# Two transformer blocks on one core: from the seventeenth weight piece on, GpSimd makes the rounded copy as well as the difference

## What was changed

The first sixteen pieces stay as they were. For every later piece GpSimd waits for the raw piece and for the product of piece i - 3, copies the raw piece to `w_hi` and then subtracts as before. All calls of `casts` beyond those pieces go from ScalarE's program; what else ScalarE does keeps its order. TensorE and the loading queue wait for the signal of whichever engine made the half.

```diff
+    FIRST = 16
+
     def early(i):
-        return i < 16 and i % 2 == 1
+        return i < FIRST and i % 2 == 1
+
+    def upper(i):
+        return weight_hi_s[i] if i < FIRST else weight_hi[i]
+
+    def lower(i):
+        return weight_lo_v[i] if early(i) else weight_lo[i]
...
-            while n_cast[0] < min(number[name, idx] + NHALF, len(pieces)):
+            while n_cast[0] < min(number[name, idx] + NHALF, FIRST):
...
-                    casts(*key)
...
     def gpsimd_program():
         for i in range(len(pieces)):
-            if early(i):
-                continue
             size, q = piece_size(i), i % NHALF
-            pool.wait_ge(*weight_hi[i])
-            G.tensor_tensor(w_lo[q][:, 0:size], raw[i % NRAW][:, 0:size], f32(w_hi[q][:, 0:size]), ALU.subtract
-                            ).then_inc(*weight_lo.tick(i))
+            if i >= FIRST:
+                pool.wait_ge(*raw_in[i % NRAW][i])
+                pool.wait_ge(*product_done[pieces[i - NHALF]])
+                G.tensor_copy(w_hi[q][:, 0:size], raw[i % NRAW][:, 0:size]).then_inc(*weight_hi.tick(i))
+            if not early(i):
+                pool.wait_ge(*upper(i))
+                G.tensor_tensor(w_lo[q][:, 0:size], raw[i % NRAW][:, 0:size], f32(w_hi[q][:, 0:size]), ALU.subtract
+                                ).then_inc(*weight_lo.tick(i))
```

More of the change, by code:

```diff
@@ L353, in build @@
     stuck, scanned, squeezed = signal("stuck"), signal("scanned"), signal("squeezed")
-    weight_hi = signal("weight_hi")
+    weight_hi_s = signal("weight_hi_by_scalar")
     hi_made, evacuated, activated = signal("hi_made"), signal("evacuated"), signal("activated")
@@ L364, in build @@
     softened, copied, combined = signal("softened"), signal("copied"), signal("combined")
-    weight_lo = signal("weight_lo")
+    weight_hi, weight_lo = signal("weight_hi"), signal("weight_lo")
     banks = Banks(known, signals)
@@ L506, in piece @@
             q = i % NHALF
-            pe.wait_ge(*weight_hi[i])
-            pe.wait_ge(*(weight_lo_v if early(i) else weight_lo)[i])
+            pe.wait_ge(*upper(i))
+            pe.wait_ge(*lower(i))
             return (w_hi[q][:, 0:kt * n].rearrange("p (k n) -> p k n", n=n),
@@ L982, in casts @@
                     act.wait_ge(*product_done[pieces[i - NHALF]])
-                S.copy(w_hi[i % NHALF][:, 0:size], raw[i % NRAW][:, 0:size]).then_inc(*weight_hi.tick(i))
+                S.copy(w_hi[i % NHALF][:, 0:size], raw[i % NRAW][:, 0:size]).then_inc(*weight_hi_s.tick(i))
         def square(what, k, src, width):
@@ L1068, in gated_sums @@
         def gated_sums(name, base, part, width, what=None):
+            if not what:
+                return
             for m in range(KD):
[L1071 to L1075, removed]
+                act.wait_ge(*added[down_piece(name, base, part, m) if part is not None else (name, m)])
+                square(what, m, xall[:, m, 0:width], width)
         def exponents(u, sink=None):
@@ L1135, in scalar_program @@
         for t in range(4):
-            casts("in_ab", 12 + t)
-            casts("in_ab", 16 + t)
             act.wait_ge(*product_done["in_ab", 16 + t])
@@ L1143, in scalar_program @@
         for t in range(4):
-            casts("in_ab", 4 + t)
             act.wait_ge(*product_done["in_ab", 4 + t])
@@ L1150, in scalar_program @@
             steps(mod_work)
-            casts("in_ab", 8 + t)
             steps(mod_work)
@@ L1156, in scalar_program @@
                          ).then_inc(*centred.tick(("conv_a", t)))
-            casts("in_ab", t)
             act.wait_ge(*gated["ya", t])
@@ L1202, in scalar_program @@
         round_modulated("mix1", 1, 0, SEG_BOTH)
-        casts("v", 0)
-        casts("v", 1)
         for b in range(6):
@@ L1209, in scalar_program @@
         for p, i in enumerate(ROPE_ORDER):
-            casts("qk", i)
             act.wait_ge(*product_done["qk", i])
@@ L1283, in scalar_program @@
         for m in range(8):
-            casts("sbqk", m)
             act.wait_ge(*product_done["sbqk", m])
@@ L1288, in scalar_program @@
                          ).then_inc(*evacuated.tick(("sbqk", m), bank=("sbqk", m)))
-        for g in range(4):
-            casts("sbv", g)
         act.wait_ge(*x_stored["all"])
@@ L1339, in scalar_program @@
             S.copy(sb_hi[:, i, :], ps(("sbo", i))).then_inc(*hi_made.tick(("sb", i)))
-        casts("dtg", 0)
         for c in range(NBLK):
@@ L1360, in scan_between @@
             for half in range(2):
-                for g in range(4):
-                    casts("z", half * 4 + g)
                 act.wait_ge(*product_done["z", half * 4 + 3])
@@ L1373, in scan_between @@
                 S.dma_start(pos, dram[f"cmp_pos_{which}"]).then_inc(*pos_in.tick(which, by=16))
-                casts("nk", which)
                 act.wait_ge(*product_done["nk", which])
@@ L1405, in scan_between @@
             for m in (2, 3):
-                casts("nk", m)
                 act.wait_ge(*product_done["nk", m])
@@ L1409, in scan_between @@
                 yield
-            for g in range(2):
-                casts("nv", g)
             act.wait_ge(*product_done["nv", 1])
@@ L1416, in scan_between @@
             for m in range(4):
-                casts("nq", m)
                 act.wait_ge(*product_done["nq", m])
@@ L1488, in merge @@
             q = merge_no[m, n]
-            casts("gate", 8 * n + m)
             act.wait_ge(*product_done["gate", 8 * n + m])
@@ L1495, in merge @@
             yield
-            casts(BRANCH[n], m)
             yield
@@ L1545, in scalar_program @@
         for m in range(KD):
-            casts("out2", m)
             act.wait_ge(*product_done["out2", m])
@@ L1590, in subs @@
                     size, q = piece_size(i), i % NHALF
-                    dve.wait_ge(*weight_hi[i])
+                    dve.wait_ge(*upper(i))
                     V.tensor_tensor(w_lo[q][:, 0:size], raw[i % NRAW][:, 0:size], f32(w_hi[q][:, 0:size]),
@@ L2286, in sync_program @@
             if i >= NRAW:
-                sp.wait_ge(*weight_hi[i - NRAW])
-                sp.wait_ge(*(weight_lo_v if early(i - NRAW) else weight_lo)[i - NRAW])
+                sp.wait_ge(*upper(i - NRAW))
+                sp.wait_ge(*lower(i - NRAW))
             nc.sync.dma_start(raw[i % NRAW][:, 0:piece_size(i)], dram[name][idx]
```

## What the kernel has to compute

```python
# first block (two layers): mods = silu(cond) @ w_mod + b_mod          # 48 pieces of weights a layer
#   layer 0: in_ab projection, gated short convolution (3 taps) and
#            gated long convolution (31 taps), out_ab; then ffn
#   layer 1: qk, v, windowed attention with context, o; then ffn
def second_block(x, ...):
    h = rms_norm(x, pre_mix_norm)
    z, xbc, dt_raw, sb_qkv, nsa_q, nsa_kv, nsa_gate, merge_gate = split(h @ w_in)
    y_ssm, y_sb, y_nsa = ssm_mixer(...), stick_breaking_attention(...), nsa_attention(...)
    x = x + rms_norm((gated sum of y @ w_br) @ w_out, post_mix_norm)
    h = rms_norm(x, pre_ffn_norm)
    u = causal_dwconv(h @ ffn_w_up, ...)
    return x + rms_norm((gelu(gate) * val) @ ffn_w_down, post_ffn_norm)
```

## Where the time went without the edit

| | |
|---|---|
| time, median of 3 | 3276.66 us |
| profiled execution | 3283.69 us, span 3282.2 us |
| TensorE | 2914.3 us busy, 89% |
| VectorE | 1353.4 us, 41% |
| ScalarE | 1130.7 us, 34%; 456.5 us of it the 451 casts at L983 |
| GpSimd | 1047.5 us, 32%; 1047.2 us of it the 443 subtractions at L2279 |
| granted TensorE clock, mean | 0.91 of full speed |

### Its profile

The page is one execution under the profiler, slowest core; times in us unless marked ns, Lnnn a source line. Parts: engine busy times, 40 slices in busy tenths (PEclk is TensorE's granted clock), DMA queues, the critical chain, the costliest instruction groups (busy, mean ns, idle before and its releaser), DMA issues.

```text
span 3282.2 us, 32850 instructions
## 1 busy us (share of the span) xinstructions
PE 2914.3 (89%) x13140; PEld 2285.8 (70%) x13140; DVE 1353.4 (41%) x2067; ACT 1130.7 (34%) x1726; POOL 1047.5 (32%) x447
## 2 busy tenths in 40 slices
PE   5887889999999788998999979997788999879996
PEld 3776668888888765445888857786655478768885
DVE  5898243313323445563323342532445531252324
ACT  4212423313323314443423334642234332343422
POOL 3334514424333222102444333231111134324442
PEclk7988789999999897898999989987768999989998
DMA  5222312212222211101223222122100023312221
GB/s 190 71 77 77 116 45 92 95 65 98 89 71 81 65 65 58 39 1 52 94 99 98 87 98 78 47 72 67 39 32 30 20 65 100 119 65 96 97 97 64
DMA packets 72280, 246.73 MB, mean 75 GB/s; under 512 B 8128, under 2 KB 8768, under 8 KB 72128
## 3 DMA queue, kind: packets, MB, share of 16 engines
q1 hardware_dynamic: 64944, 228.78, 21.2%
q10 hardware_dynamic: 7184, 15.84, 1.4%
HBM read 240.40 MB, written 4.19 MB: 75 GB/s over the span
## 4 chain that ended last, share of the span: by engine, by line
PE 72%; DVE 17%; ACT 6%; issue 2%; DMA 2%; POOL 1%; ACTq 0%; DVEq 0%; SPq 0%
PE psum L530 19%; PE psum L532 19%; PE psum L531 19%; DVE conv L1818 5%; PE psum L619 3%; PE psum L607 2%; ACT scores L1088 1%; DVE scratch L1682 1%; DVE small L1734 1%; PE psum L569 1%; DVE rstd L1609 1%; PE psum L547 1%; PE psum L548 1%; PE psum L549 1%; PE psum L570 1%
## 5 line engine op out<-in xcount | busy, mean ns | idle before, releaser
L2279 POOL TENSOR_TENSOR w_lo<-w_raw,w_hi 128x1024 fp32r<-128x1024 f32 (+2 forms) x443 | 1047.2, 2370 | 2200.3 <-ACT w_hi L983 2199.9
L530 PE MATMUL psum<-h_hi,w_hi 128*128 128x512 f32 (+1 forms) x2272 | 856.0, 377 | 60.8 <-DVE h_lo L1626 31.4
L531 PE MATMUL psum<-h_lo,w_hi 128*128 128x512 f32 (+1 forms) x2272 | 844.1, 372 | 0.0
L532 PE MATMUL psum<-h_hi,w_lo 128*128 128x512 f32 (+1 forms) x2272 | 842.8, 371 | 0.0
L983 ACT CAST w_hi<-w_raw 128x1024 fp32r<-128x1024 f32 (+2 forms) x451 | 456.5, 1016 | 423.9 <-PE psum L532 292.4
L530 PEld LDWEIGHTS psum<-h_hi,w_hi 128*128 128x128 f32 x2272 | 438.8, 193 | 159.0 <-issue 56.4
L1682 DVE SCALAR_TENSOR_TENSOR scratch<-psum,params,scratch 128x511 f32<-128x511 f32 (+3 forms) x400 | 268.2, 689 | 587.4 <-ACT scratch L1053 544.0
L531 PEld LDWEIGHTS psum<-h_lo,w_hi 128*128 128x128 f32 x2272 | 439.3, 193 | 72.6 <-issue 2.2
L532 PEld LDWEIGHTS psum<-h_hi,w_lo 128*128 128x128 f32 x2272 | 438.1, 193 | 72.9
L530 PE MATMUL psum<-g_hi,w_hi 128*128 128x512 f32 (+1 forms) x704 | 257.2, 365 | 3.1 <-DVE g_lo L1706 3.1
L531 PE MATMUL psum<-g_lo,w_hi 128*128 128x512 f32 (+1 forms) x704 | 257.0, 365 | 0.0
(11 more groups left out here) (324 smaller groups left out, 3419.9 us busy)
## 6 DMA issues: line engine op xcount, KB each, us to landing
w_raw<-in_up SPq DMA_DIRECT2D x132, 512.0 KB, 3.4
w_raw<-in_mod SPq DMA_DIRECT2D x96, 512.0 KB, 3.4
w_raw<-in_down SPq DMA_DIRECT2D x48, 512.0 KB, 3.4
w_raw<-in_gate SPq DMA_DIRECT2D x24, 512.0 KB, 3.4
w_raw<-in_in_ab SPq DMA_DIRECT2D x20, 512.0 KB, 3.4
w_raw<-in_down_end SPq DMA_DIRECT2D x24, 384.0 KB, 3.0
w_raw<-in_xbc SPq DMA_DIRECT2D x16, 512.0 KB, 3.4
w_raw<-in_qk SPq DMA_DIRECT2D x10, 512.0 KB, 3.4
```

Source lines behind the costliest of these rows:

```text
L530: T.matmul(to, hi[:, k, :], a_hi, start=k == 0, stop=False)
L531: T.matmul(to, hi[:, k, :], a_lo, start=False, stop=False)
L532: ins = T.matmul(to, lo[:, k, :], a_hi, start=False, stop=k == kt - 1)
L2279: G.tensor_tensor(w_lo[q][:, 0:size], raw[i % NRAW][:, 0:size], f32(w_hi[q][:, 0:size]), ALU.subtract).then_inc(*weight_lo.tick(i))
```

## On the chip

Slower: a run takes 2.8% more time than it did.

After the change the kernel takes 3371.5 us (median of 4 runs, 3365.5 to 3377.2) against 3276.0 us before: ratio 1.0282, 95% interval 1.0262 to 1.0303, so 2.8% slower. The forecast was 3318 us with 3362 as the upper bound; the direction held, the size did not.

The account below looks back on a forecast made before the run. The prediction took the long convolution, paced by VectorE, and the modulation weights behind it to decide: 3276.7 + 45 + 12 - 15, about 3318 us, 8 times in 10 between 3284 and 3362.

Parts of the forecast that it names:

- GpSimd and VectorE hold each other up: Long convolution: five taps beside three GpSimd subtractions take 11.33 us instead of 5.3; 1.9 us of VectorE per subtraction.
- The side that the prediction argued against: One-input copy near 1 us doesn't hold VectorE, convolution and modulation run no longer, freed ScalarE gains: about 3258 us; faster 0.10.
- The convolution's term: Long convolution: 33 added GpSimd copies of 1.7 us, each costing VectorE 0.8 of that, add 45 us.
- The run of modulation pieces: Behind the convolution: a piece takes about 4.1 us instead of 2.4, perhaps seven of 11 on the path, adding 12 us.
- What is given back: 435 casts of 1.05 us leave ScalarE, which is on the path mainly in attention and scan: 15 us gained.
- three buffers hide it: Outside convolution and modulation run: a piece keeps TensorE busy far longer than 4.1 us, so three buffers hide the copy.

Follow-up runs that it names:

- fills only: Against the kernel after the change: from the seventeenth piece GpSimd reads nothing, filling the lower half four times and 32 columns of the upper once; 3230.8 us.

## Afterwards

### Why the prediction was right in direction and wrong in size

**Main cause.** GpSimd's weight work holds up VectorE's instructions, and the change gave GpSimd both more of it and a start that no longer follows ScalarE's. It is hardly that weights come late: with fills in place of GpSimd's reads from the seventeenth piece on, the piece took longer (3.9 us instead of 3.4), and the kernel took 3230.8 us, 49 us less than before. Most of that is the convolution, 55 us shorter since the subtraction's hold went too; of the rest only the run of modulation pieces behind it (7.8 us) and the attention (10.3) grew by more than 3 us. The added work alone (ScalarE still making the copies, GpSimd making one more of its own) took 3330.4 us, 52 more than before; the moved start alone (a copy of 32 columns) 3304.0 us, 25 more; both together 95 more. The two don't add up: the excess lies in the attention (31.1 us longer, against 10.2 with the work and 10.1 with the start alone) and in the scan with the block-sparse attention (23.0, against 0.2 and 8.6).

**GpSimd and VectorE hold each other up: right.** The prediction built on five taps taking 11.33 us beside three subtractions. With nothing read by GpSimd the 120 taps of the long convolution took 126.0 us, 1.05 each, against 187.9 before and 201.6 after. The Trainium skill says so on "SBUF — State Buffer", section "Who interferes with whom": a VectorE instruction with two SBUF inputs contends with a GpSimd instruction that reads SBUF and not with one that only writes. The traces agree: with a fill of 0.95 us in place of the copy the convolution grew by 1.6 us, with the copy by 19.4. The side that the prediction argued against, a copy of near 1 us that holds nothing, was right on the copy's time and wrong on the hold (its 15 us of gain alone would give 3262 us, not 3258).

**The convolution's term, 45 us: right mechanism, too large.** It was 33 copies at 1.7 us each, of which 0.8 was to be VectorE's. Measured: the stretch grew by 19.4 us. The copy takes 1.04 us alone, and with one more GpSimd copy per piece and the old start the stretch grew by 18.3 us over 33 copies, 0.55 us for each: about half of the copy's own time, not 0.8 of it (the taps alone grew by 22.0 us, to 209.9, or 0.67 for each). Both factors were too high.

**The run of modulation pieces, 12 us: too large.** It became 5.2 us longer: copy and subtraction ran back to back there, but at 3.4 us a piece and not the 4.1 that the prediction had. Late weights do show here: TensorE's waits for GpSimd's halves in this run grew from 2.1 to 10.1 us, and with fills of 3.9 us a piece the run grew by 7.8 us.

**What is given back, 15 us in attention and scan: this step failed, with the wrong sign.** ScalarE lost 406 us of work, but the attention with its modulation pieces became 31.1 us longer and the scan with the block-sparse attention 23.0 us. Outside the convolution the prediction asked only whether a piece comes late for TensorE ("three buffers hide it") and put VectorE's holds at nothing. In the attention VectorE is busy about half of the time, but its steps lie on the path between two TensorE steps: 36 scalings of the scores took 33.8 us instead of 20.1, and TensorE's waits for VectorE's copies behind them grew from 2.4 to 16.2 us. A single step on 4 columns took 2.23 us instead of 0.17 where a subtraction began just ahead. Before, GpSimd began when ScalarE reached its cast, and had nothing more to do behind two subtractions; after, three pieces of 3.4 us follow each other from when the buffers come free. In the scan with the block-sparse attention 24 steps on 4 columns (one of them outside) took 15.3 us instead of 3.9; how much of the 23.0 us each step makes was not taken apart. With the change for the attention's fifteen modulation pieces alone the kernel took 3303.3 us and the attention 24.1 more. The gain itself was near nothing: with the same GpSimd work from ScalarE's old places, ScalarE making full casts or only 32 columns of each, the attention grew by 10.2 and 10.1 us and the scan with the block-sparse attention by 0.2 and -0.9.

**Left out: the start.** With GpSimd making both halves but starting from ScalarE's old places (a copy of 32 columns there) the kernel took 3315.4 us, 56 us less than after the change, with GpSimd busy no less (1550 us against 1537). Scan and block-sparse attention then lost nothing, the attention 10.1 us. Of the 35 us that are left, 17.9 are the convolution's.

**Left out: the granted clock.** In the attention it fell from 0.80 to 0.69 of full speed between the two traces, a larger part of the stretch at 1.2 GHz instead of 2.4; the same 459 matmuls were busy 144.0 us before and 168.9 after. With nothing changed ahead of the attention (the fifteen pieces alone) it fell to 0.70, so it is not inherited from earlier stages. That VectorE's holds come first (its busy time there grew by 16 us) and TensorE then waits and runs slower is argued from the waits. With fills in place of the copies VectorE was busy in this stretch just as long (103.9 us against 104.0) and TensorE waited for its copies as long (16.0 us), yet the stretch grew by 19.4 us and the clock was 0.76: about 12 of the 31 us go with the clock, though fills also put zeros into the products, so no run separates the two cleanly.

### What to carry to other kernels

Work moved to GpSimd can be charged to VectorE, and not only where VectorE is always busy: look for VectorE steps between two TensorE steps, and price each at up to one whole GpSimd instruction (2 us here, on a step of 0.17). Where VectorE is off the path such holds can cost nothing, as in the first feed-forward here: 36 us more of VectorE, none of the kernel. What an engine's place in the order does as a brake is part of the kernel: when a helper is freed to run as early as it can, ask which steps it will now run into. An operation that only writes can tell a hold by reading from plain lateness.

### What the runs showed of the hardware

- GpSimd on 128 x 1024 fp32, alone: copy to fp32r 1.04 us (as fast as ScalarE's cast, 1.05), subtraction 2.35, fill 0.95.
- The hold goes both ways: beside the taps a copy took 1.59 us on average and a subtraction 2.92.
- Fills leave the taps alone but not VectorE's one-input scaling of scores: 32.6 us before, 43.0 with fills only, 46.3 after the change. The Trainium skill, "SBUF — State Buffer", section "Who interferes with whom", says that a `tensor_scalar` can enter a 2-port mode and in it contends with GpSimd, and does not limit this to GpSimd's reads; the trace agrees in that it was held, and doesn't show the mode.
- VectorE's feed-forward taps that read one of their two tensors from PSUM were not held: after the change 388 of these 400 ran beside a GpSimd instruction, and none took over 0.75 us, as before.
- The granted clock in the attention fell from 0.80 to 0.69 of full speed while VectorE's busy time there rose from 87.7 to 104.0 us, and TensorE's waits for its copies from 2.4 to 16.2.
